# Identity products on TensorE in two waits of a mixture-of-experts front, and one list round moved behind a copy

### What is the reference?

```python
def _route(xf, w_router, router_bias):
    s = jax.nn.sigmoid((xf @ w_router).astype(jnp.float32))
    sb = s + router_bias.astype(jnp.float32)
    g_score = lax.top_k(sb.reshape(N, N_GROUPS, N_EXPERTS // N_GROUPS), 2)[0].sum(-1)
    _, g_idx = lax.top_k(g_score, TOPK_GROUPS)          # 4 of 8 groups
    ...
    _, idx = lax.top_k(jnp.where(e_mask, sb, -jnp.inf), TOP_K)   # 8 of 64 experts
    ...
def _swiglu(x, wg, wu, wd):
    return (jax.nn.silu(x @ wg) * (x @ wu)) @ wd
# for each expert: y[token] += weight * _swiglu(x[token], wg[e], wu[e], wd[e])
```

### What does the change do?

TensorE gets a helper that multiplies the 128x128 identity with itself into a bank part that nobody reads. It is called with 24 products between the modulation chunk and the wait for the selection, and with 12 ahead of the wait for the first gather. VectorE makes two rounds of the list ahead of the first rows' copy instead of three, and six behind it instead of five. All of this happens once in each of the two layers.

```diff
@@ VectorE, moe_front @@
-                list_rows(run, listed, tab2, range(3))
+                list_rows(run, listed, tab2, range(2))
@@ VectorE, experts @@
                 rows_turned(0, 0)
-                list_rows(run, listed, tab2, range(3, CAP // 8)).then_inc(signal("tab2_ready"), 1)
+                list_rows(run, listed, tab2, range(2, CAP // 8)).then_inc(signal("tab2_ready"), 1)
@@ TensorE @@
+            def idle_products(n):
+
+                for _ in range(n):
+                    mm(psum[1][:, 0:P], ident[:, :], ident[:, :], start=True, stop=True)
+
             def moe_front(l):
...
                 ada(FRONT_ADA[l])
+                idle_products(24)
                 wait(pe, "chosen", l + 1)
@@ TensorE, experts @@
                 late.wait_freed(pe, FRONT_ADA[l])
+                idle_products(12)
                 rows(0, 0, 0, fresh=True)
```

### What did one profiled run look like?

How to read it: one execution, slowest core, us unless ns; L and a number is a source line. 1 busy time by engine, 2 the same in 40 slices (tenths; PEclk the granted TensorE clock), 3 DMA queues, 4 the chain that set the end, 5 groups by cost and what they waited for, 6 DMA issues and landing times. The chain is left out here.

```text
span 1961.2 us, 32413 instructions
## 1 busy us (share of the span) xinstructions
PE 1624.9 (83%) x12561; PEld 999.0 (51%) x12562; DVE 632.6 (32%) x1740; ACT 279.0 (14%) x609; POOL 336.1 (17%) x417
## 2 busy tenths in 40 slices
PE   6999989787879887877799877788877899987775
PEld 4456655554445554443456655545544555544442
DVE  1212246611323331231521244447313233321225
ACT  0222221011011111010012122211111111110010
POOL 3000100222222222221001100001222222222220
PEclk8999999799999999998899888887999999999997
DMA  9478974799999999997944499995999999999965
GB/s 355 186 269 336 343 292 161 310 424 423 423 378 397 420 420 406 397 404 294 372 138 143 140 375 372 373 351 210 382 423 425 390 421 409 422 422 407 420 277 242
DMA packets 113862, 674.05 MB, mean 344 GB/s; under 512 B 26679, under 2 KB 39095, under 8 KB 73300
## 3 DMA queue, kind: packets, MB, share of 16 engines
q1 hardware_dynamic: 66736, 571.24, 72.2%
q10 hardware_dynamic: 21236, 54.92, 7.9%
q0 software_dynamic: 25776, 46.27, 6.5%
HBM read 651.03 MB, written 46.94 MB: 356 GB/s over the span
## 5 line engine op out<-in xcount | busy, mean ns | idle before, releaser
L2511 PE MATMUL bank<-ring,work 128*64 128x256 f32 x4128 | 487.6, 389 | 109.4 <-DMA ring<-in_exp_w 104.8
L2511 PEld LDWEIGHTS bank<-ring,work 128*64 128x64 f32 x4128 | 330.8, 140 | 302.7 <-issue 115.0
L2523 PE MATMUL bank<-ring,work 128*64 128x512 f32 x1032 | 251.6, 605 | 63.8 <-DVE work L1916 60.4
L903 POOL DMA_INDIRECT work<-u_d,work x128 | 132.2, 1033 | 761.6 <-DVE work L1884 447.0
L1884 DVE COPY work<-work 128x1 int32<-128x1 int32 (+1 forms) x122 | 18.7, 154 | 633.9 <-ACT work L1301 633.5
L2227 PE MATMUL bank<-ring,uT 128*128 128x512 f32 (+1 forms) x768 | 219.0, 499 | 3.2 <-DMA ring<-in_fox_w_o 2.7
L2227 PEld LDWEIGHTS bank<-ring,uT 128*128 128x128 f32 (+1 forms) x768 | 104.2, 168 | 112.2 <-issue 98.2
L910 POOL DMA_INDIRECT pair_d<-work x128 | 132.8, 1037 | 116.5 <-issue 67.7
L2523 PEld LDWEIGHTS bank<-ring,work 128*64 128x64 f32 x1032 | 74.0, 136 | 151.7 <-issue 146.5
L1295 ACT COPY work<-bank 128x512 f32<-128x512 f32 x128 | 75.0, 586 | 371.5 <-PE bank L2523 370.9
L1301 ACT ACTIVATE work<-bank 128x128 f32<-128x128 f32 x128 | 35.5, 277 | 510.8 <-PE bank L2511 510.8
(11 more groups left out here) (389 smaller groups left out, 1555.4 us busy)
## 6 DMA issues: line engine op xcount, KB each, us to landing
ring<-in_exp_w SPq DMA_DIRECT2D x128, 2048.0 KB, 21.1
ring<-in_exp_w SPq DMA_DIRECT2D x128, 1024.0 KB, 20.6
ring<-in_ada_w SPq DMA_DIRECT2D x24, 2048.0 KB, 11.8
ring<-in_cache_k SPq DMA_DIRECT2D x64, 512.0 KB, 14.1
ring<-in_cache_v SPq DMA_DIRECT2D x64, 512.0 KB, 15.5
ring<-in_gla_w_in SPq DMA_DIRECT2D x6, 2048.0 KB, 16.8
ring<-pair_d ACTq DMA_DIRECT2D x6, 2048.0 KB, 21.1
ring<-in_kv_w_mod SPq DMA_DIRECT2D x4, 2048.0 KB, 10.2
```

What stands on the lines that cost most here:

```text
L903: pool.indirect_dma_start(out=xg[:, s, :], out_offset=None, in_=u_d, in_offset=bass.IndirectOffsetOnAxis(ap=xi[:, s:s + 1], axis=0), bound ...
L2511: ins = mm(psum[s][64 * c:64 * c + 64, 0:2 * P].rearrange("p (a n) -> p a n", a=2), xT[:, s, j * P + 64 * half:j * P + 64 * half + 64], gu ...
L2523: ins = mm(psum[3 + s][64 * c:64 * c + 64, :], hT[:, s, 64 * f:64 * f + 64], w[:, f, c * 512:(c + 1) * 512], start=(f == 0), stop=(f == 1) ...
```

### How long did it take before?

| | before |
|---|---|
| median of 3 runs | 1966.36 us (1965.7 to 1967.8) |
| profiled execution, its own time | 1962.93 us |
| profiled execution, span | 1961.2 us |
| TensorE products busy | 1624.9 us (83%) |
| TensorE weight loads busy | 999.0 us (51%) |
| VectorE busy | 632.6 us (32%) |
| mean granted TensorE clock | 0.942 |
| DMA | 674.05 MB, mean 344 GB/s |

### Faster or slower?

Change in run time: +0.43%.

| | before | after |
|---|---|---|
| median (six runs each) | 1965.91 us (1960.95 to 1967.8) | 1974.42 us (1969.34 to 1981.91) |
| ratio to before | | 1.0043, 95% interval 1.0023 to 1.0063 |
| profiled execution, its own time and span | 1962.93 and 1961.2 us | 1969.34 and 1967.7 us |

What follows compares the result with a forecast made beforehand. VectorE's list chain up to the first hidden product was taken to pace weight refilling. Of at most 4 us (1962.4), it booked 1 us in the first layer and 0.5 in the second: 1964.8 us, likely 1961.5 to 1968.0.

Steps and rivals of the forecast that it cites:

- VectorE's list chain: Each layer's front: unbroken VectorE work ahead of the first hidden product, which paces weight refilling; only its waits can shrink.
- A product takes 0.22 to 0.28 us at full clock: Added TensorE products: estimated from four turns taking 1.10 us at half clock; 24 products take 5.3 to 6.7 us.
- the 12 later ones some 5 us: Ahead of the first gathered rows: the clock may fall again, so 12 products take some 5 us where 0.75 was idle.
- The 24 overrun by little in the first layer and by about 2 us in the second: Wait for the selection: 24 products slightly exceed the first layer's gap and overrun the second's by about 2 us.
- A gain of 1 us in the first layer and 0.5 us in the second: Both layers' fronts: the part of the possible 2.0 us a layer that the prediction booked as saved.
- The strongest way to the other side: Both fills run at half clock, delaying ranks and rows 3 us a layer, 1972 us; slower by over 0.2% had 0.14.
- the gain that was named as the most: Both fronts at full clock throughout: about half the ranks wait and all the row-number wait go, some 2.0 us a layer.

### Why was the prediction wrong?

The main cause of the 8.5 us is the 12 products ahead of the first gather. They ran mostly at half clock and held up the turn of the first rows, so VectorE stood idle 2.5 and 3.8 us (in the first and the second layer) ahead of its copy of them, and the table in which its list of tokens ends, behind that copy, came 2.3 and 2.8 us late. TensorE, through with the first expert's gate and up by then, waited 3.06 us for the table in each layer, its clock fell, and the products behind ran slow, which cost another 2.8 and 1.5 us. Together 9.4 us by the traces. With the 12 products left out the ratio to the kernel before was 1.0005 (0.9982 to 1.0027); with the 24 left out it stayed at 1.0052 (1.0027 to 1.0076); and of two kernels that differ by the 12 alone, both with the moved round and without the 24, the one with them took 1973.75 us and the other 1967.09, and the traces show 8.0 us. By the traces the moved round adds to the loss: with three rounds kept beside both fills it was 5.8 us instead of 9.4. The time does not resolve that (ratio 1.0032, 1.0006 to 1.0058), nor a cost of the round by itself (1.0003, with 2.6 us in the trace). The 12 products with nothing else changed were not run.

The prediction was 1964.8 us, between 1961.5 and 1968.0, most likely within 0.2% of the kernel before; the median was 1974.42. Point by point:

- *What sets the pace is VectorE's list chain up to the first hidden product, not the gate and up.* This held: gate and up took 3.67 us instead of 5.41 in the first layer, and no gain came of it.
- *A product takes 0.22 to 0.28 us at full clock, and the 12 later ones some 5 us, since the clock falls before them.* This held: 24 took 5.62 us, 0.234 us each; the 12 took 4.63 us at a mean clock of 0.61 in the first layer, 5.49 us at 0.51 in the second (both to their modelled end).
- *The 24 overrun by little in the first layer and by about 2 us in the second.* In the profile after it was the other way about: TensorE came to the ranks 1.7 us after the selection in the first layer and 0.8 us after it in the second. In the first, the modulation chunk ahead of the 24 had taken 3.33 us this time instead of 1.95. Over the four kernels with the 24 products the delay was 0.3 us where that chunk took 1.95 us, and some 2.2 us where it took 3.64 us, in either layer. So both sizes were right, and which layer gets which is chance.
- *A gain of 1 us in the first layer and 0.5 us in the second.* This is the step that failed, with its sign. The prediction had said that the 12 products take some 5 us where 0.75 us was idle, and that VectorE would wait for the rows with three quarters of its list still to do, and then booked a gain, with no price for that wait. The earlier start of the list was worth 0.2 and 1.0 us, in sum near the 1.5 booked, but the wait behind it measured 2.5 and 3.8 us. VectorE's work up to the table is the same, so its new wait goes straight into the table's time: 2.5 less 0.2 and 3.8 less 1.0 us are the 2.3 and 2.8 us by which it is late.
- *What was not seen: the wait that a faster gate and up makes.* Before, in the first layer, gate and up at half clock ended at 366.98 us and the table left VectorE at 367.14. With gate and up at full clock and a later table, a hole of 3.06 us opened between them, and the down products ran 3.68 us instead of 1.94. With 12 more products in that hole the clock stayed full and 4.3 us came back by the trace (ratio 1.0015, 0.9992 to 1.0037). The traces of all seven kernels fit: from the first hidden product to the end of the second expert's gate and up, the six fronts in which TensorE waited 2 to 3 us for the table took 7.9 to 9.4 us, and of the eight in which it waited 0.2 to 1.1 us seven took 6.56 us. The eighth, in the second layer of the kernel with the moved round alone, waited 0.3 us and took 8.2.
- *The strongest way to the other side, both fills at half clock, 3 us a layer, 1972 us.* Its size was near the 1974.4 measured, in part by luck: the table came 2.3 and 2.8 us late, close to the 3, but the 24 ran at full clock, only the 12 held up the rows, and the clock lost behind the table was not in it.

Even the gain that was named as the most, 2.0 us a layer, was not to be had from the earlier products alone. With the 12 products left out and the 24 kept, the first gather was issued 1.0 us earlier in the first layer than before, but the rows were turned 0.8 us later, counted from the selection's start, as the DMA engines were full with weights until shortly before. That the gather waits for the burst is read from when the two end in the traces; a kernel with the weights issued later wasn't tried.

On the clock, the down products behind the wait of 3.06 us ran at a granted clock of 0.50, and at 1.00 with 12 products in that wait. The Trainium skill, "TensorE: Matmul & The Clock Gate", section "HAM oscillation — how this bites in real kernels", tells of a kernel whose products start throttled because they come after a long wait of the array. The traces agree with that here, but for the one front named above, which lost the clock behind short waits. The added products filled the wait in which the clock had been lost before, and so made a new wait of the same kind further on.

### What carries over to other kernels?

Products that only keep TensorE's clock up must end before the data for the next real product arrive: size them at half clock, for that is the clock at which they may run (the 12 here had 0.61 and 0.51), and count what stands behind them on the queue (here 4.6 to 5.5 us went into a gap of 0.75 and 2.0 us). Before speeding up a stretch, look at what the engine waits for right behind it; if the other engine's chain ends at the same moment, the faster stretch only turns into a wait there, and the wait can cost the clock. And work moved behind a wait is added to the chain if the engine has nothing else to do while it waits; here the traces alone show it.

### What did the runs show of the hardware?

The clock fell from 1.00 to 0.50 near 351 us in a stretch where TensorE was busy 1.00 of each microsecond from 349 to 352. What it did ahead of the fall were ranks and row numbers, products that write three columns or one, with a busy share of 0.62 from 348 to 349, and the first counts of 64 columns. The same kernel finds the clock in different places from layer to layer: the modulation chunk took 1.95 and 3.54 us in the two layers before, 3.33 and 2.39 us after, with the same instructions ahead of it, so one trace's clock can't be taken for the next run's.
